# Centred pooling means: band products on TensorE replaced by running sums on VectorE, and output banks released half by half

## The chip, the cores and the metric

The kernel runs on the 8 cores of one Trainium2 chip, each core with two of the 16 batch entries, with no traffic between cores. The metric is the device time of the slowest core in microseconds, the median over runs. Engines: TensorE (PE, with its weight loads PEld), VectorE (DVE), ScalarE (ACT), GpSimd (POOL), SyncE (SP, which issues DMAs).

## The reference, cut to what matters

One layer over latent tokens x (16, 4096, 1024) and context tokens (16, 256, 1024). After RMSNorm and modulation one input projection gives pool x (512 columns), pool gate, q, k, v, attention gate and merge gates. Branch A pools; branch B is windowed grouped-query attention with context keys and a sink. Both are gated, projected, merged, and projected once more. The part that the change touches:

```python
POOL_WINDOWS = (2, 4, 8, 16)           # one window per channel group of 128
def pool_mixer(xa, pool_w, pool_scale):
    xg = xa.reshape(B, L, POOL_GROUPS, POOL_GC)
    csum = jnp.cumsum(xg.astype(jnp.float32), axis=1)
    P = jnp.concatenate([jnp.zeros_like(csum[:, :1]), csum], axis=1)
    for g, w in enumerate(POOL_WINDOWS):
        lo = jnp.clip(t - w // 2, 0, L)
        hi = jnp.clip(t + w // 2, 0, L)
        cnt = (hi - lo).astype(jnp.float32)[None, :, None]
        mean = (P[:, hi, g] - P[:, lo, g]) / cnt
        outs.append(mean - xg[:, :, g].astype(jnp.float32))
    y = jnp.einsum('bsgc,gcd->bsgd', pooled, pool_w).reshape(B, L, POOL_WIDTH)
    return y * pool_scale
...
y_a = pool_mixer(xa, pool_w, pool_scale) * jax.nn.silu(ga)
merged = g[..., :D_MODEL] * (y_a @ w_branch_a) + g[..., D_MODEL:] * (y_b @ w_branch_b)
return merged @ w_out
```

## The kernel before, in words

**Work.** A core walks through 2 x (2 context tiles + 32 latent tiles) of 128 tokens. L0, L1, L2 are the first latent tiles, which an opening written out by hand (down to the loop over k) interleaves with the loading of weights; from L3 on one loop over k does a latent tile per pass. The pool weights and pool_scale are folded into the xa columns of the input projection at the start (`fold`), so pooling is linear and comes after the projection.

**Order.** Each engine has a program of its own (`pe_program`, `act_program`, `dve_program`, `pool_program`, `sp_program`) in which the stages (kv, q, gb, out, xa_, pv, ga, pool, gm, A, B...) are called in an order written by hand. An engine executes in its program's order; between engines stand semaphores: `Sig` counts signals, `w.wait_ge(*d_pooled[k])` waits for the one of tile k. TensorE's order in a regular tile k: scores qk(k, 0, self/c0/c1); A(k-1, 0), B(k-1, 0); kv(k+1); A(k-1, 1), B(k-1, 1); q(k+1, 0), q(k+1, 1); three scores; gb(k, 0); out(k-1); xa_(k+1); pv(k, 0); scores prev and c0; gb(k, 1); scores c1 and next; ga(k); pool(k); gm(k, 0, 0); pv(k, 1); three more gm. So pool(k) is consumed by A(k, 0) at the head of the next pass. VectorE's order around it: fin(k-1), pv(k, 0) (denominators), gb(k, 1), pvfin(k, 0), ga(k), pool(k), norm_stat(k+2), pv(k, 1), pvfin(k, 1), modulate(k+2), then A(k, 0), B(k, 0) of the next pass.

**PSUM.** The eight banks are given out by `Banks`: `one` takes the bank that was taken longest ago, `pair` the pair, `hold` a pair that stays out of reach until `release`. With a bank goes the signal that empties it; whoever takes it next waits for that signal on TensorE. `hold` for out(k) sets `d_fin[k, 1]`, the second of fin's two VectorE instructions (L1348), for both banks of the pair.

**Projections.** `by_tokens` (L438) holds 128x128 of the tile's transposed h as weights and streams 512 columns of W: 8 matmuls, tokens on the partitions. `by_columns` (L446) holds W and streams the tile's 128 tokens: 32 matmuls, columns on the partitions; only ga uses it.

**Pooling before.** xa by tokens, evacuated by ScalarE (L935) into one of three ring buffers. pool (L571 to L594, matmuls at L579) takes xa of tiles k-1, k and k+1 as weights against a band matrix of 128 columns per group and two pieces of 8 columns at its edges: 12 matmuls, the result by columns in a bank. VectorE multiplies it by Ga (L1307) into `pooled`.

**Other lines the steps touch.** L551 pv; L535 scores; L605 A; L613 B; L628 out; L948 exponentials; L954, L960, L968 gates' tanh; L893, L899 norm of x on ScalarE; L1213 modulate; L1226, L1229 rope; L1282 pvfin; L1294 gb; L1298 ga; L1318 A; L1325 B; L1624 masks; L1636 Gbr. A line of `wait_ge` alone shows as L70.

Of the kernel before, what the change touches and what calls it, by code (L numbers as in the profile page):

```python
# [43 lines left out]
class Counting:  # L44
# [28 lines left out]
class Banks:  # L73
# [49 lines left out]
def band_tables():  # L123
    ss = np.arange(128)[:, None]
    tt = np.arange(128)[None, :]
    eye = (ss == tt).astype(np.float64)
    mid = np.zeros((128, 4, 128), np.float64)
    edge = np.zeros((128, 4, 4, 8), np.float64)
    for g, w in enumerate(POOL_WINDOWS):
        h = w // 2  # L130
        mid[:, g, :] = ((ss >= tt - h) & (ss < tt + h)) / w - eye
        lo = np.maximum(tt - h, 0)
        edge[:, g, 0, :] = (((ss >= lo) & (ss < tt + h)) / (tt + h - lo) - eye)[:, 0:8]
        hi = np.minimum(tt + h, 128)
        edge[:, g, 1, :] = (((ss >= tt - h) & (ss < hi)) / (hi - (tt - h)) - eye)[:, 120:128]
        edge[:, g, 2, :] = (((ss - 128 >= tt - h) & (ss - 128 < tt + h)) / w)[:, 0:8]
        edge[:, g, 3, :] = (((ss + 128 >= tt - h) & (ss + 128 < tt + h)) / w)[:, 120:128]
    return np.concatenate([mid.reshape(128, 512), edge.reshape(128, 128)], axis=1).astype(np.float32)


def build_program(L):
# [16 lines left out]
    band_d = din("band", [128, 640])  # L158
# [264 lines left out]
    def pe_program(e):  # L423
# [114 lines left out]
        def pv(k, p):  # L538
            j = bank["pv", k, p] = banks.hold((d_yb, (k, p)))
# [31 lines left out]
        def pool(k):  # L571
            j = bank["pool", k] = banks.one((d_pooled, (k,)))
            w.wait_ge(*band_in[0])
            w.wait_ge(*a_xa[k])
            if not last(k):
                w.wait_ge(*a_xa[k + 1])
            for g in range(4):
                def mm(kk, c0, c1, boff, start, stop):
                    return e.matmul(out=pb(j, g * 128 + c0, [[1, c1 - c0]]), lhsT=xa[kk % NR][:, g * 128:(g + 1) * 128],  # L579
                                    rhs=band[:, boff:boff + c1 - c0], start=start, stop=stop)  # L580
                mid, edge = g * 128, 512 + g * 32
                if first(k):
                    mm(k, 0, 8, edge, True, True)
                    mm(k, 8, 128, mid + 8, True, False)
                elif last(k):
                    mm(k, 120, 128, edge + 8, True, True)
                    mm(k, 0, 120, mid, True, False)
                else:
                    mm(k, 0, 128, mid, True, False)
                if not first(k):  # L590
                    end = mm(k - 1, 0, 8, edge + 16, False, last(k))
                if not last(k):
                    end = mm(k + 1, 120, 128, edge + 24, False, True)
            end.then_inc(*p_pool(k))  # L594

# [25 lines left out]
        def out(k):  # L621
            j = bank["out", k] = banks.hold((d_fin, (k, 1)))
# [143 lines left out]
        for k in range(L3, NW):  # L766
# [57 lines left out]
            pool(k)  # L824
# [1319 lines left out]
```

## Time and profile before

| | us |
|---|---|
| median of 3 runs | 2326.07 (2325.25 to 2434.07) |
| the profiled execution, own time | 2327.45 |
| its span (core 3, the slowest) | 2325.9 |
| spans of the eight cores | 2313.3 to 2325.9, clock 0.990 to 0.993 |

A "busy" share counts the time in which an engine executes. The chain of work is followed back from the last instruction; a piece of another engine in it is time in which TensorE stood still. A matmul's own duration (379 ns for 512 columns) is longer than the distance to the next one (216 ns), since they overlap; the chain's pieces count distances.

### The profile page before, as it was taken

The page shows a single profiled execution, that of the slowest core. Times are in us where ns is not written, and L with a number is a line of the kernel's source. Part 1 is how long each engine was busy: PE and PEld are TensorE (multiplying, and loading weights), DVE is VectorE, ACT ScalarE, POOL GpSimd, SP SyncE. Part 2 cuts the span into 40 slices and gives each one's busy share as a digit, 9 for nine tenths or more (in the row PEclk, how much of TensorE's full clock was granted, in tenths as well). Part 3 has the DMA queues.
Part 4 walks back from the last instruction along what each step waited for, and adds up shares of the span by engine and source line. Part 5 has one row for each costly group of instructions (what it writes and reads, how often), then busy time and mean ns, then how long its engine had stood idle before and what let it go on. Part 6 is the DMA issues. An engine that isn't in the chain of part 4 may idle for free.

```text
span 2325.9 us, 50724 instructions; the slowest of 8 cores (2313.3 to 2325.9 us)
## 1 busy us (share of the span) xinstructions
PE 2220.7 (95%) x17172; PEld 1106.7 (48%) x17172; DVE 933.6 (40%) x2326; ACT 1138.3 (49%) x1563; POOL 1002.5 (43%) x987
## 2 busy tenths in 40 slices
PE   5879999999999999999999999999999999999997
PEld 2443454445445445445444445445445445544543
DVE  1523434434444443443444444443443444444342
ACT  2433554455455445455445455455455445545552
POOL 1334445445445444444534445444444544544442
PEclk8999999999999999999999999999999999999999
DMA  9973222222222222222232222222232222223221
GB/s 250 208 104 100 74 66 65 69 70 59 67 70 61 65 74 60 65 74 67 64 81 78 64 70 61 65 73 65 67 69 70 59 67 70 61 65 74 63 58 35
DMA packets 315593, 177.20 MB, mean 76 GB/s; under 512 B 286416, under 2 KB 294736, under 8 KB 312528
## 3 DMA queue, kind: packets, MB, share of 16 engines
q1 hardware_dynamic: 312608, 152.83, 25.2%
q0 software_dynamic: 2736, 21.14, 5.3%
q8 instruction: 146, 2.39, 0.5%
q14 instruction: 103, 0.84, 0.1%
HBM read 89.50 MB, written 33.56 MB: 53 GB/s over the span
## 4 chain that ended last, share of the span: by engine, by line
PE 88%; DVE 3%; issue 2%; DMA 2%; ACT 2%; POOL 1%; SPq 1%; DVEq 0%; POOLq 0%; ACTq 0%
PE pball L438 46%; PE pball L628 9%; PE pball L613 9%; PE pball L551 6%; PE pball L535 5%; PE pball L446 5%; PE pball L605 5%; DVE s_mv L1348 2%; DMA s_hT<-s_xsb 1%; PE pball L464 1%; PE pball L579 1%; ACT s_xsb L893 1%; ACT s_PT L948 1%; SPq L1913 1%; DMA s_Wb<-w_mod 0%
## 5 line engine op out<-in xcount | busy, mean ns | idle before, releaser
L438 PE MATMUL pball<-s_W,s_hT 128*128 128x512 bf16 x5072 | 1175.7, 381 | 40.7 <-DVE s_mv L1348 32.0
L438 PEld LDWEIGHTS pball<-s_W,s_hT 128*128 128x128 bf16 x5072 | 478.4, 98 | 632.5 <-issue 100.4
L948 ACT ACTIVATE s_PT<-pball 128x1024 bf16<-128x1024 f32 x632 | 605.7, 1025 | 340.6 <-PE pball L535 340.3
L1624 POOL TENSOR_SCALAR_AFFINE_SELECT s_PT<-s_PT 128x1024 bf16<-128x1024 bf16 x248 | 267.7, 1091 | 67.9 <-ACT s_PT L948 67.9
L968 ACT ACTIVATE s_Tm<-pball 128x512 bf16<-128x512 f32 x252 | 150.5, 597 | 271.5 <-PE pball L438 266.3
L1607 POOL TENSOR_TENSOR s_krot<-s_rt 128x256 bf16<-128x256 f32 x63 | 45.6, 724 | 536.9 <-DVE s_rt L1229 536.9
L613 PE MATMUL pball<-s_Wb,s_ybT 128*128 128x512 bf16 x992 | 236.4, 381 | 0.1
L1213 DVE TENSOR_SCALAR s_hT<-s_hT,s_gs,s_sh 128x128 bf16<-128x128 bf16 x528 | 126.9, 315 | 260.0 <-DMA s_hT<-s_xsb 260.0
L628 PE MATMUL pball<-s_Wo,s_mgT 128*128 128x512 bf16 x1008 | 229.5, 381 | 0.7 <-DMA s_mgT<-s_yb 0.7
L1649 POOL TENSOR_TENSOR s_yb<-s_mu,s_mv 128x512 bf16<-128x512 f32 x124 | 157.1, 1267 | 131.9 <-DVE s_mv L1325 131.9
L1616 POOL TENSOR_TENSOR s_qrot<-s_rt 128x512 bf16<-128x512 f32 x125 | 158.3, 1266 | 109.3 <-DVE s_rt L1229 85.5
L551 PE MATMUL pball<-s_Vr,s_PT 128*128 128x65 bf16 x3008 | 174.4, 193 | 8.8 <-POOL s_PT L1624 5.0
L551 PEld LDWEIGHTS pball<-s_Vr,s_PT 128*128 128x128 bf16 x3008 | 165.8, 97 | 31.5 <-issue 9.9
L1294 DVE SCALAR_TENSOR_TENSOR s_Gb<-s_Gb,pball 128x512 bf16<-128x512 bf16 x124 | 85.4, 688 | 203.5 <-ACT s_Gb L954 203.5
L551 PE MATMUL pball<-s_vc,s_PT 128*128 128x65 bf16 x2048 | 162.6, 193 | 0.0
L628 PEld LDWEIGHTS pball<-s_Wo,s_mgT 128*128 128x128 bf16 x1008 | 98.9, 98 | 120.2 <-issue 3.1
L1226 DVE TENSOR_TENSOR s_rt<-pball,s_ropet 128x256 f32<-128x256 f32 x186 | 111.3, 598 | 111.4 <-POOL s_qrot L1616 95.7
L613 PEld LDWEIGHTS pball<-s_Wb,s_ybT 128*128 128x128 bf16 x992 | 97.4, 98 | 118.8 <-issue 3.2
L975 ACT ACTIVATE s_xsb<-pball 128x1024 bf16<-128x1024 f32 x64 | 65.6, 1024 | 172.7 <-PE pball L628 172.7
L1318 DVE SCALAR_TENSOR_TENSOR s_mu<-s_Tm,pball 128x512 f32<-128x512 bf16 x126 | 86.3, 685 | 158.3 <-POOL s_yb L1649 145.9
L1596 POOL TENSOR_TENSOR s_small<-s_small,s_mh 128x1 f32<-128x1 f32 x68 | 37.3, 548 | 251.2 <-DVE s_small L1193 251.2
L1636 POOL TENSOR_TENSOR s_Gbr<-s_Gb,s_small 128x512 f32<-128x512 bf16 x124 | 129.2, 1042 | 20.7 <-DVE s_small L1273 20.6
(142 smaller groups left out, 2187.6 us busy)
## 6 DMA issues: line engine op xcount, KB each, us to landing
s_xt<-x SPq DMA_DIRECT2D x66, 512.0 KB, 3.8
y<-s_xt SPq DMA_DIRECT2D x64, 512.0 KB, 2.6
s_W<-w_all POOLq DMA_DIRECT2D x10, 1024.0 KB, 20.3
s_W<-w_mod SPq DMA_DIRECT2D x2, 2048.0 KB, 27.4
s_ropet<-rope SPq DMA_DIRECT2D x63, 64.0 KB, 3.4
s_Wo<-w_all POOLq DMA_DIRECT2D x3, 1024.0 KB, 15.0
s_Wb<-w_mod SPq DMA_DIRECT2D x1, 2048.0 KB, 11.0
s_Wo<-w_mod SPq DMA_DIRECT2D x1, 2048.0 KB, 16.8
```

What stands on the lines that cost most here:

```text
L438: mm = e.matmul(out=pb(j), lhsT=hTs[hslot(k)][:, c * 128:(c + 1) * 128], rhs=W[:, blk, c, :], start=(c == 0), stop=(c == 7))
L446: mm = e.matmul(out=pb(j, c4 * 128, [[1, 128]]), lhsT=W[:, blk, c, c4 * 128:(c4 + 1) * 128], rhs=hTs[hslot(k)][:, c * 128:(c + 1) * 128], ...
L551: mm = e.matmul(out=pb(j, par * 512 + r * 128, [[1, 65]]), lhsT=PT[pt_at[k, p, name]][:, par, r * 128:(r + 1) * 128], rhs=vals, start=(ti ...
L613: mm = e.matmul(out=pb(j), lhsT=ybT_of(k)[:, c * 128:(c + 1) * 128], rhs=Wb[:, rd, c, :], start=(c == 0), stop=(c == 7))
L628: mm = e.matmul(out=pb(j, nb * 512), lhsT=mgT_of(k)[:, c * 128:(c + 1) * 128], rhs=Wo[:, nb, c, :], start=(c == 0), stop=(c == 7))
L948: e.activation(out=PTf[s], in_=pb(bank["sc", k, p, name], 0, [[1, 1024]]), func=AF.Exp, scale=0.125).then_inc(*a_exp(k, p, name))
L968: e.activation(out=Tm_of(k, half * 2 + rd), in_=pb(bank["gm", k, half, rd]), func=AF.Tanh, scale=0.5).then_inc(*a_gm(k, half, rd))
L1213: e.tensor_scalar(out=h, in0=h, scalar1=gs[:, c * 4 + j:c * 4 + j + 1], scalar2=sh[:, c * 4 + j:c * 4 + j + 1], op0=ALU.mult, op1=ALU.add) ...
L1616: e.tensor_tensor(out=qrot_of(k, nb), in0=ra[:], in1=rb[:], op=ALU.add).then_inc(*g_rope(k, nb))
L1624: e.affine_select(out=pt, in_=pt, pattern=[[0, 8], [-tri, 128]], compare_op=ALU.is_ge, fill=0.0, base=0, channel_multiplier=tri).then_inc( ...
L1636: e.tensor_tensor(out=view(Gbr, 0, [[256, 2], [64, 4], [1, 64]]), in0=view_of(Gb_of(k), p * 512, [[64, 2], [128, 4], [1, 64]]), in1=view(s ...
L1649: e.tensor_tensor(out=mg_of(k)[:, rd * 512:(rd + 1) * 512], in0=mu[:], in1=mv[:], op=ALU.add).then_inc(*g_mg(k, rd))
```

## The change

Pooling moves from TensorE to VectorE. xa is projected by columns (channels on the partitions, tokens along the free axis). ScalarE evacuates it into X, a buffer of 4 groups x 144 columns: 9 of the tile before, 128 of the tile, 7 of the tile after; two small copies fill the halos of X of k-1 and of k. VectorE makes each window sum as a running sum (one `tensor_tensor_scan` per group: add the element that enters, subtract the one that leaves, starting from a carry of the tile before), saves the last column as the next carry, subtracts window x token, and multiplies by Ga. The division by the window size goes into the folded weights; rows at the ends of the sequence are mended by a factor from a table. pool(k) leaves TensorE's program and moves in VectorE's loop from ahead of norm_stat(k+2) to behind pvfin(k, 1). Each bank of a pair gets a signal of its own: out's low bank `d_fin[k, 0]`, its high bank `d_fin[k, 1]`. The three band tables, the ring xa and the signal p_pool go; the opening's pool(L0), pool(L1), pool(L2) go on TensorE and stay where they are on VectorE. The diff, cut to its core, the banks and TensorE first:

```diff
-    def take(self, js, emptied):
-        self.n += 1
-        for j in js:
-            for sig, key in self.emptied[j]:
-                self.w.wait_ge(*sig[key])
-            self.taken[j], self.emptied[j] = self.n, emptied
-        return js[0]
+    def take(self, j, emptied):
+        for sig, key in self.emptied[j]:
+            self.w.wait_ge(*sig[key])
+        self.taken[j], self.emptied[j] = self.n, emptied
...
+    def pair(self, low, high):
         j = min((q for q in range(0, 8, 2) if not self.held & {q, q + 1}), key=lambda q: max(self.taken[q], self.taken[q + 1]))
+        self.n += 1
+        self.take(j, (low,))
+        self.take(j + 1, (high,))
+        return j
...
+    X = [sb(f"X{i}", [128, 4, 144], BF16) for i in range(2)]
+    S = sb("S", [128, 512], F32)
+    carry = sb("carry", [128, 4], F32)
+    edge = sb("edge", [128, 32], F32)
...
         def xa_(k):
-            j = bank["xa", k] = banks.one((a_xa, (k,)))
-            by_tokens(k, 3, j).then_inc(*p_xa(k))
+            j = bank["xa", k] = banks.one((a_xa, (k, "own") if first(k) else (k,)))
+            by_columns(k, 3, j).then_inc(*p_xa(k))
...
         def out(k):
-            j = bank["out", k] = banks.hold((d_fin, (k, 1)))
+            j = bank["out", k] = banks.hold((d_fin, (k, 0)), (d_fin, (k, 1)))
...
             if not last(k):
                 qT_(k + 1, 1)
                 ga(k)
-            pool(k)
             gm(k, 0, 0)
             pv(k, 1)
```

On ScalarE, xa's evacuation:

```diff
         def xa_(k):
+            j = bank["xa", k]
             w.wait_ge(*p_xa[k])
-            if k > L2:
-                w.wait_ge(*p_pool[user_after(ring_before(k))])
-            e.activation(out=xa[k % NR][:], in_=pb(bank["xa", k]), func=AF.Copy).then_inc(*a_xa(k))
+            if X_before(k) is not None:
+                w.wait_ge(*d_pooled[X_before(k)])
+            e.activation(out=X_of(k, 0, 4, 9, 128), in_=pb(j, 0, [[128, 4], [1, 128]]), func=AF.Copy).then_inc(*a_xa(k, "own"))
+            if not first(k):
+                e.activation(out=X_of(k - 1, 0, 4, 137, 7), in_=pb(j, 0, [[128, 4], [1, 7]]), func=AF.Copy)
+                w.wait_ge(*a_xa[k - 1, "own"])
+                e.activation(out=X_of(k, 0, 4, 0, 9), in_=X_of(k - 1, 0, 4, 128, 9), func=AF.Copy).then_inc(*a_xa(k))
```

On VectorE, pool and its place in the loop:

```diff
         def pool(k):
-            w.wait_ge(*p_pool[k])
+            w.wait_ge(*a_xa[k, "own"])
+            if not last(k):
+                w.wait_ge(*a_xa[k + 1])
...
+            for g in range(4):
+                h = POOL_WINDOWS[g] // 2
+                i = e.tensor_tensor_scan(out=S[:, g * 128:(g + 1) * 128], data0=X_of(k, g, 1, 9 + h - 1, 128), data1=X_of(k, g, 1, 9 - h - 1, 128),
+                                         initial=carry[:, g:g + 1], op0=ALU.add, op1=ALU.subtract)
+            i.then_inc(*d_scan(k, "sum"))
+            w.wait_ge(*d_scan[k, "sum"])
+            e.tensor_copy(out=carry[:], in_=view(S, 127, [[128, 4]])).then_inc(*d_carry(k, "last"))
+            w.wait_ge(*d_carry[k, "last"])
...
+            for g in range(4):
+                i = e.scalar_tensor_tensor(out=S[:, g * 128:(g + 1) * 128], in0=X_of(k, g, 1, 9, 128), scalar=-float(POOL_WINDOWS[g]),
+                                           in1=S[:, g * 128:(g + 1) * 128], op0=ALU.mult, op1=ALU.add)
+            i.then_inc(*d_scan(k, "less"))
+            w.wait_ge(*d_scan[k, "less"])
             w.wait_ge(*d_ga[k])
...
-            e.tensor_tensor(out=pooled_of(k), in0=pb(bank["pool", k]), in1=Ga[:], op=ALU.mult).then_inc(*d_pooled(k))
+            e.tensor_tensor(out=pooled_of(k), in0=S[:], in1=Ga[:], op=ALU.mult).then_inc(*d_pooled(k))
...
                 ga(k)
-            pool(k)
             norm_stat(k + 2)
             pv(k, 1)
             pvfin(k, 1)
+            pool(k)
             ybT_(k, 1)
```

On GpSimd, the halos at the ends of a sequence:

```diff
+        def xa_(k):
+            if first(k):
+                if k > L0:
+                    w.wait_ge(*d_pooled[k - 4])
+                e.memset(X_of(k, 0, 4, 0, 9), 0.0).then_inc(*g_halo(k))
+            elif last(k):
+                w.wait_ge(*d_pooled[k - 2])
+                e.memset(X_of(k, 0, 4, 137, 7), 0.0).then_inc(*g_halo(k))
```

For the first tile of a sequence pool(k) has a memset and three small reductions ahead of the scans, and for the first and last one multiplication of the edge columns by the table. One weight load of GpSimd (Wo's first half) waits for d_pooled[L2] and a_xa[L3] as well, since X of L2 lies in its space.

## Rows read from the trace of the kernel before

**Rows 1.** The page: busy time of each engine, the chain by engine

```profile
PE 2220.7 (95%) x17172; PEld 1106.7 (48%) x17172; DVE 933.6 (40%) x2326; ACT 1138.3 (49%) x1563; POOL 1002.5 (43%) x987
...
PE 88%; DVE 3%; issue 2%; DMA 2%; ACT 2%; POOL 1%; SPq 1%; DVEq 0%; POOLq 0%; ACTq 0%
```

**Rows 2.** The waits: who waited for whom: us in total, times, longest

```profile
PE pball L438 <- DVE s_mv L1348: 32.0, 59, 1.7
```

**Rows 3.** The chain in order of time, one tile: start us, us, what

```profile
1086.25 1.22 PE pball L551 x40
...
1090.37 0.54 PE pball L535 x4
1090.91 1.89 PE pball L446 x32
1092.80 0.40 PE pball L579 x12
...
1118.60 1.73 PE pball L438 x8
...
1121.67 0.75 DVE s_mv L1348
```

**Rows 4.** Timeline of VectorE, the same tile: start us, us, engine, line

```profile
1086.93 0.75 DVE L1348 SCALAR_TENSOR_TENSOR s_Gbr<-pball,s_small,s_gg 128x512 f32<-128x512 f32 x1 [0.88 <-POOL s_small L1655]
1087.60 0.74 DVE L1348 SCALAR_TENSOR_TENSOR s_mv<-pball,s_small,s_gg 128x512 f32<-128x512 f32 x1
...
1091.23 0.69 DVE L1294 SCALAR_TENSOR_TENSOR s_Gb<-s_Gb,pball 128x512 bf16<-128x512 bf16 x1 [2.51 <-ACT s_Gb L954]
1091.84 0.69 DVE L1282 TENSOR_TENSOR s_yb<-pball,s_Gbr 128x512 bf16<-128x512 f32 x1
1093.66 0.69 DVE L1298 SCALAR_TENSOR_TENSOR s_Ga<-s_Ga,pball 128x512 bf16<-128x512 bf16 x1 [1.14 <-ACT s_Ga L960]
1094.45 0.69 DVE L1307 TENSOR_TENSOR s_pooled<-pball,s_Ga 128x512 bf16<-128x512 f32 x1
1096.91 0.15 DVE L1193 TENSOR_SCALAR s_small<-s_small 128x1 f32<-128x1 f32 x1 [1.77 <-ACT s_xsb L893]
...
1098.93 0.69 DVE L1282 TENSOR_TENSOR s_yb<-pball,s_Gbr 128x512 bf16<-128x512 f32 x1 [1.45 <-POOL s_Gbr L1636]
1103.89 1.88 DVE L1213 TENSOR_SCALAR s_hT<-s_hT,s_gs,s_sh 128x128 bf16<-128x128 bf16 x8 [4.26 <-DMA s_hT<-s_xsb]
...
1106.87 0.42 DVE L1226 TENSOR_TENSOR s_rt<-pball,s_ropet 128x256 f32<-128x256 f32 x1
1107.21 0.48 DVE L1229 TENSOR_TENSOR s_rt<-pball,s_ropet 128x128 f32<-128x128 f32 x2
```

**Rows 5.** Timeline of TensorE, the same tile

```profile
1088.49 1.89 PE L438 MATMUL pball<-s_W,s_hT 128*128 128x512 bf16 x8 [0.49 <-DVE s_mv L1348]
...
1094.79 0.22 PE L551 MATMUL pball<-s_Vr,s_PT 128*128 128x65 bf16 x2
...
1102.02 1.04 PE L605 MATMUL pball<-s_Wa,s_pooled 128*128 128x512 bf16 x4
```

**Rows 6.** Timeline of ScalarE around xa's evacuation, and V's evacuation

```profile
1086.40 0.60 ACT L935 ACTIVATE s_xa<-pball 128x512 bf16<-128x512 f32 x1 [0.61 <-PE pball L438]
1087.88 1.94 ACT L948 ACTIVATE s_PT<-pball 128x1024 bf16<-128x1024 f32 x2 [0.89 <-PE pball L535]
...
1107.78 0.38 ACT L929 ACTIVATE s_Vr<-pball 128x256 bf16<-128x256 f32 x1 [2.95 <-DVE s_rt L1229]
```

**Rows 7.** The opening: timelines of VectorE, then ScalarE, around pool(L0)

```profile
127.16 0.69 DVE L1307 TENSOR_TENSOR s_xt<-pball,s_Ga 128x512 bf16<-128x512 f32 x1 [0.42 <-PE pball L579]
...
128.94 0.60 ACT L960 ACTIVATE s_Ga<-pball 128x512 bf16<-128x512 f32 x1 [1.33 <-PE pball L446]
```

**Rows 8.** The batch change: timelines of VectorE, then TensorE

```profile
1196.28 0.69 DVE L1282 TENSOR_TENSOR s_yb<-pball,s_Gbr 128x512 bf16<-128x512 f32 x1 [1.44 <-POOL s_Gbr L1636]
...
1198.28 1.03 PE L605 MATMUL pball<-s_Wa,s_pooled 128*128 128x512 bf16 x4
```

More of the change, by code:

```diff
@@ L120, in rope_tables, with edge_table @@
     return out.reshape(nt, 128, 128).astype(np.float32)
[L123 to L128, printed above, removed]
+def edge_table():
+    out = np.ones((4, 8), np.float32)
     for g, w in enumerate(POOL_WINDOWS):
         h = w // 2
[L131 to L138, printed above, removed]
+        out[g, 0:h] = w / (h + np.arange(h))
+    return out.reshape(1, 32)
 def build_program(L):
@@ L157, in build_program @@
     rope_d = din("rope", [NT, 128, 128])
-    band_d = din("band", [128, 640])
+    edge_d = din("edge", [1, 32])
     y_d = nc.dram_tensor("y", [BPC, L, D], F32, kind="ExternalOutput").ap()
@@ L304, in mgT_of, with X_of, X_before @@
         return own_mgT.get(k, flat(mgT, 1024))
+    def X_of(k, g0, n, off, size):
+        a = Wof[:, 3072:3648] if k == L2 else X[work[k][2] % 2][:]
+        return AP(a.tensor, a.offset + g0 * 144 + off, [list(a.ap[0])] + ([[144, n]] if n > 1 else []) + [[1, size]])
+    def X_before(k):
+        return {L0: None, L1: None, L2: None, L3: L1, L4: L0}.get(k, k - 4 if work[k][2] < 2 else k - 2)
     def Tm_of(k, t):
@@ L538, in pv @@
         def pv(k, p):
-            j = bank["pv", k, p] = banks.hold((d_yb, (k, p)))
+            j = bank["pv", k, p] = banks.hold((d_yb, (k, p)), (d_yb, (k, p)))
             names = [n for kk, pp, n in pt_at if (kk, pp) == (k, p)]
@@ L569, in ga @@
             by_columns(k, 6, j).then_inc(*p_ga(k))
[L571 to L594, printed above, removed]
         def gm(k, half, rd):
@@ L1300, in pool @@
         def pool(k):
-            w.wait_ge(*p_pool[k])
+            w.wait_ge(*a_xa[k, "own"])
+            if not last(k):
+                w.wait_ge(*a_xa[k + 1])
+            if first(k) or last(k):
+                w.wait_ge(*edge_in[0])
+                w.wait_ge(*g_halo[k])
+            if first(k):
+                e.memset(carry[:, 0:1], 0.0)
+                for g in range(1, 4):
+                    i = e.tensor_reduce(out=carry[:, g:g + 1], in_=X_of(k, g, 1, 9, POOL_WINDOWS[g] // 2 - 1), op=ALU.add, axis=mybir.AxisListType.X)
+                i.then_inc(*d_carry(k, "first"))
+                w.wait_ge(*d_carry[k, "first"])
+            else:
+                w.wait_ge(*d_carry[k - 1, "last"])
+            for g in range(4):
[6 more added lines that the diff above has]
+            w.wait_ge(*d_carry[k, "last"])
+            if first(k):
+                e.tensor_tensor(out=view(S, 0, [[128, 4], [1, 8]]), in0=view(S, 0, [[128, 4], [1, 8]]), in1=view(edge, 0, [[8, 4], [1, 8]]),
+                                op=ALU.mult).then_inc(*d_scan(k, "edge"))
+                w.wait_ge(*d_scan[k, "edge"])
+            if last(k):
+                e.tensor_tensor(out=view(S, 121, [[128, 4], [1, 7]]), in0=view(S, 121, [[128, 4], [1, 7]]), in1=view(edge, 7, [[8, 4], [-1, 7]]),
+                                op=ALU.mult).then_inc(*d_scan(k, "edge"))
+                w.wait_ge(*d_scan[k, "edge"])
+            for g in range(4):
+                i = e.scalar_tensor_tensor(out=S[:, g * 128:(g + 1) * 128], in0=X_of(k, g, 1, 9, 128), scalar=-float(POOL_WINDOWS[g]),
+                                           in1=S[:, g * 128:(g + 1) * 128], op0=ALU.mult, op1=ALU.add)
+            i.then_inc(*d_scan(k, "less"))
+            w.wait_ge(*d_scan[k, "less"])
             w.wait_ge(*d_ga[k])
@@ L1577, in wload, with edge_load @@
             e.dma_start(out=dst[i] if i in dst else W[:, i], in_=wall_d[i]).then_inc(*w_in[i](0))
-        def band_load():
-            e.dma_start(out=band[:], in_=band_d).then_inc(*band_in(0))
+        def edge_load():
+            e.dma_start(out=edge[:], in_=edge_d.partition_broadcast(128)).then_inc(*edge_in(0))
+        def xa_(k):
+            if first(k):
+                if k > L0:
[4 more added lines that the diff above has]
+                e.memset(X_of(k, 0, 4, 137, 7), 0.0).then_inc(*g_halo(k))
         def wmod_load(blk):
@@ L2106, in _prep_shared @@
         "rope": rope_tables(L),
-        "band": band_tables(),
+        "edge": edge_table(),
     }
```

51 lines of the change are left out of this document (28 added, 23 removed).

## The prediction

> **What bounds the kernel now.** I read the page first. TensorE is busy 95% of the span, every other engine under 50% [rows 1], at a mean granted clock of 0.99. The chain that ended last is 88% TensorE [rows 1]. So TensorE's own work sets the time, plus whatever makes it stop. The list of waits, read second, names one stop that comes back in nearly every tile: the query-gate product at L438 waits for the high half of the output's evacuation, DVE s_mv L1348, 59 times, 32.0 us in all [rows 2]. The chain in order of time, read third, gives one regular tile: from one L1348 wait (1087.60) to the next (1121.67) it is 34.07 us, and the chain leaves TensorE only there [rows 3, 4]. The timelines of VectorE and TensorE, read last, give the slot of each piece [rows 4, 5]; VectorE has a gap of 4.26 us ahead of L1213, where it waits for the transposed x [rows 4].
>
> The sum below is made against the profiled execution's own time, 2327.45 us: its span of 2325.9 and 1.55 around it, which the change does not touch.
>
> **The change, part by part (one regular tile; 59 of them, the count of [rows 2]).**
>
> *The band products go.* Twelve products at L579 take 0.40 us of the chain [rows 3]. TensorE is the bound, so -0.40.
>
> *xa by columns.* 32 products of 128 columns instead of 8 of 512: ga has that form already and takes 1.89 us, xa's group of eight (at 1118.60) 1.73 [rows 3]. So +0.16. It stands ahead of the L1348 wait, which I take into the next sum.
>
> *Each half of the output bank released by its own reader.* The query gate's second product takes, of the eight banks, the one taken longest ago. I went through the take order of one tile, with and without pool's bank: in both, it gets the low bank of out(k-1). Before, that bank waited for fin's second half, which ends at 1087.60 + 0.74 = 1088.34; TensorE starts 0.15 later, at 1088.49 [rows 4, 5]. The first half ends at 1086.93 + 0.75 = 1087.68, so the bank is free for TensorE at 1087.83. TensorE itself is done with its earlier work at 1087.47 plus 0.54 for four scores (the x4 group behind the gate) = 1088.01 [rows 3], and with the slower xa at 1088.17. So it starts at 1088.17 in place of 1088.49: -0.32, with the +0.16 of xa inside it. What comes next in line for banks then: the gate-a product takes the high bank (released 1088.34, wanted about 1090.6), and with pool's bank gone the second pv takes the banks of the first, the next scores those of the second, each free over a microsecond ahead. Nothing there.
>
> *ScalarE.* xa's evacuation (0.60 us at 1086.40) gets two small copies behind it, 28 and 36 elements wide. The nearest row is 0.38 for 256 columns; with 0.60 for 512, a column costs 0.22/256, so 28 to 36 of them take 0.38 - 0.19 = 0.2 [rows 6]. The next exponentials start at 1087.88 only, so 0.5 + 2 x 0.2 ends by about 1087.4, and with xa's 0.16 delay by 1087.5; the bank is wanted by the score c0 at 1087.9. Hidden: 0. With 0.38 each, the bank comes about 0.1 late in each tile: +6 us in all, kept for the range. From below it is 0, since ScalarE ahead of a waiting TensorE gives nothing back.
>
> *VectorE's pooling.* This is the large term. It moves behind the second pvfin (row 1098.93), so it can start one step later, 0.61 (the step from 1091.23 to 1091.84), at 1099.54 [rows 4]. It is four scans, a copy, four multiply-subtracts, and the product with Ga, each stage waiting for the one before. Prices from rows:
> - A step of a 512-wide two-input operation is 0.61, its last 0.69, so 0.09 of tail. Two 128-wide ones take 0.48: (0.48 - 0.09)/2 = 0.20 a step. A 256-wide one has a step of 0.34 (1106.87 to 1107.21) [rows 4].
> - A scalar read from memory adds 0.06: L1348's step is 0.67 against 0.61 [rows 4].
> - A dependent stage starts 0.10 after the end of the one before (ga to pooled, 1094.35 to 1094.45) [rows 4]. Tiny operations take 0.15 (1096.91).
> - A scan is in no row. As cheap as any 128-wide one it is 0.26 with its scalar; as dear as a 512-wide one 0.73. It reads two streams and needs each sum before it can start the next, so I take the row of double its width, which is also the next one above its own: 0.34 + 0.06 = 0.40.
>
> Length: scans 4 x 0.40 + 0.09 = 1.69; wait 0.10; copy 0.15; wait 0.10; four multiply-subtracts 4 x 0.20 + 0.09 = 0.89; wait 0.10; product 0.69. Sum 3.72 us. It ends at 1103.26, and TensorE can have it at 1103.41 (0.15 as above). VectorE's next work starts at 1103.89, when the transposed x has landed [rows 4], so in VectorE's own queue it is hidden. But TensorE wants the result for A(k, 0) at 1102.02 [rows 5]. So TensorE waits 1.39 us in each tile, where the old pooled (done at 1095.14) was never late. The distance from the second pvfin to A is 7.23 - 4.14 = 3.09 us, counted from pv's start at 1094.79 [rows 5], and pulling pv earlier moves both together: VectorE's chain from pv runs through ScalarE's square, the reciprocal and GpSimd's Gbr, none of which the change shortens.
>
> The Trainium skill bears on the scan's price (DVE: opcode table, instruction layouts, handler registers and perf-mode slots, section 6, Datapath and trigger behaviour): it says the built-in scan carries its result back through an earlier stage and runs at half throughput. No run here shows it yet. By that rule the value taken stands; by full throughput the sum would be the first rival's. Nothing above needs this paragraph.
>
> *What the wait at A pushes.* Queued behind A on TensorE is everything else of the tile. VectorE, GpSimd and the transposes of K, Q and the merged rows then meet a TensorE that is 1.4 us later. kv's product ends 1.4 later, so K's rope, rotation and transpose move by about 1.1, less than TensorE's own delay; the output product, which now follows its transposed input closely, gets slack. I add nothing.
>
> *The second halo copy, edge loads, GpSimd's memsets:* once per sequence end, under 1 us, hidden by its idle time.
>
> **Sum.** Per tile +1.39 - 0.32 - 0.40 = +0.67 us; times 59 = +39.5 us. Before the loop, VectorE's pool(L0) starts up to 0.4 ahead of the old 127.16, since it waits for no band product [rows 7], but is 3.72 + about 1.0 long (memset, three reductions, edge factor, each priced as the tiny row of 0.15 with its share of waits). ScalarE's gate for L1, at 128.94, waits for it till about 131.5, since both use Ga, and the next exponentials stand behind it in ScalarE's order [rows 7]: +2.6, and pool(L1) another 0.5. At the batch change A stands 2.0 us behind the pvfin (1196.28 to 1198.28 [rows 8]), 1.1 closer than in a tile: 2.5 of wait, less the tile's savings, +2. The last tile +1. In all +6. So 2327.45 + 39.5 + 6 = 2373.0 for the profiled execution; the median of the runs is 1.4 below it, so 2371.5, 2.0% above before. I round down for what the early part of the kernel saves in TensorE work (3 x 0.24): 2371.
>
> **Rivals.**
> 1. *The scan runs as fast as any other 128-wide operation* (0.26): pooling 3.16 us, the wait at A 0.83, per tile +0.11: 2327.45 + 6.5 + 5 - 1.4 = 2338. For it: every two-input row of VectorE costs its width. Against: none of them feeds its result back.
> 2. *Faster: the pooling fits in front of A.* TensorE's slot ends at 1102.02, so each us of pooling below 3.72 gives back as much; the kernel gets faster once it is under 3.72 - 0.67 = 3.05 us. If narrow pieces cost a quarter of a 512-wide one (0.15), it is 0.69 + 0.10 + 0.15 + 0.10 + 0.69 + 0.10 + 0.69 = 2.52: wait 0.19, per tile -0.53: -31 + 4 gives 2299. Hidden altogether, -0.72 x 59 = -42.5: 2284 at best. Against: the 0.20 step of 128-wide rows.
> 3. *The scan costs as much as a 512-wide row with its scalar* (0.73): pooling 5.04, wait 2.71, per tile +1.99, and it runs 0.7 into the modulation: 2327 + 117 + 8 = 2452.
> 4. *The freed half-bank gives nothing* (the change does not do what it says): another product than I traced takes it, or TensorE waits elsewhere. Then 0.32 of gain is gone: +0.99 x 59 + 6: 2390.
> 5. *The waits spread*: ScalarE's copies at 0.38, each stage's wait at 0.2 instead of 0.10, the kv chain late: +0.3 per tile: 2389.
>
> **Chances.** Forecast (pooling 3.5 to 4.0 us) 0.50; rival 1 0.16; rival 2 0.08; rival 3 0.07; rival 4 0.06; rival 5 0.13. This kernel's measurement tells about 2% from no change, and that edge, 2372.6, lies beside the forecast. Slower by over 2%: half of the forecast's, rivals 3 and 4, and most of 5: 0.47. Faster by over 2% (under 2279.5) needs more than rival 2 can give: 0.03. The rest, 0.50, within 2%. Range: from a little below rival 1 to beyond rivals 4 and 5, 2322 to 2408; it leaves out rivals 2 and 3.
>
> **What the profile after would show.** TensorE A (L605's successor) waiting for VectorE s_pooled some 60 times, about 1.4 us each, 80 us in all; the wait for L1348 from 32 us to under 5; TensorE's busy sum down by about 15 us; VectorE's up by about 3.0 x 64 = 190 us; scans of about 0.4 us each; the tile 34.7 us instead of 34.07. The prediction is wrong if the scans have a step of 0.26 or 0.7, if A does not wait, or if the wait at the query gate stays.

## The result, and the profile after

The changed kernel is slower: it takes 2355.4 us (2355.36 and 2355.51), the ratio to before is 1.0128 with a 95% interval of 1.0084 to 1.0172. In some executions of any kernel the cores of one die show a lower clock and take longer, and every comparison here leaves those out (two of the four of this kernel, 2557.28 and 2587.49 us). The forecast was 2371 us, +45; measured are +28 (2355.36 against 2327.45 in the profiled executions).

The page after: TensorE's busy sum fell by 29 us, and yet it holds only 71% of the chain, where it held 88% [rows 1]; VectorE's busy sum rose by 180 us. The forecast had 15 us less and 190 us more.

```profile
PE 2191.7 (93%) x17940; PEld 1155.2 (49%) x17940; DVE 1113.9 (47%) x2917; ACT 1148.3 (49%) x1687; POOL 1002.7 (43%) x991
...
PE 71%; DVE 11%; issue 6%; POOL 4%; ACT 4%; DMA 3%; DVEq 0%; POOLq 0%; ACTq 0%; SPq 0%
```

Here the other engines' share of the chain is not time in which TensorE stood still. In the tile shown below, the chain runs through ScalarE, GpSimd and VectorE from 1104.2 to 1112.6, and TensorE works for all of that time but the last 1.34 us: its own work is shorter there than the way from pv to the pooled tile.

The waits of the changed kernel (who waited for whom: us in total, times, longest):

```profile
PE pball L584 <- DVE s_pooled L1325: 85.8, 61, 2.6
```

L584 is A. It waits for the pooled tile 61 times, 1.41 us on average. The old wait of 59 tiles for fin's second half (32.0 us, [rows 2]) is in the list no more. So the shape is the one forecast: one stop goes, a larger one comes.

The timeline of VectorE in a regular tile after, which answers to [rows 4]:

```profile
1108.14 0.69 DVE L1265 TENSOR_TENSOR s_yb<-pball,s_Gbr 128x512 bf16<-128x512 f32 x1 [1.45 <-POOL s_Gbr L1665]
1108.74 1.60 DVE L1301 TENSOR_TENSOR_SCAN s_S<-s_X,s_carry 128x128 f32<-128x128 bf16 x4
1110.45 0.17 DVE L1305 COPY s_carry<-s_S 128x4 f32<-128x4 f32 x1
1110.72 0.90 DVE L1316 SCALAR_TENSOR_TENSOR s_S<-s_X,s_S 128x128 f32<-128x128 bf16 x4
1111.80 0.69 DVE L1325 TENSOR_TENSOR s_pooled<-s_S,s_Ga 128x512 bf16<-128x512 f32 x1 [0.17 <-DVE s_S L1316]
1113.10 1.88 DVE L1196 TENSOR_SCALAR s_hT<-s_hT,s_gs,s_sh 128x128 bf16<-128x128 bf16 x8 [0.61 <-DMA s_hT<-s_xsb]
```

Pooling runs from 1108.74 to 1112.49: 3.75 us, forecast 3.72. The second pvfin's step to it is 0.60, and TensorE starts A 0.14 after its end. GpSimd does nothing meanwhile: it ends a product at 1108.03, and its next row is

```profile
1118.44 0.72 POOL L1636 TENSOR_TENSOR s_krot<-s_rt 128x256 bf16<-128x256 f32 x1 [10.40 <-DVE s_rt L1212]
```

The timeline of TensorE over the same tile and the head of the next gate (the answer to [rows 5]):

```profile
1098.10 1.90 PE L442 MATMUL pball<-s_W,s_hT 128*128 128x512 bf16 x8
...
1100.47 1.96 PE L450 MATMUL pball<-s_hT,s_W 128*128 128x128 bf16 x32
1102.26 1.89 PE L442 MATMUL pball<-s_W,s_hT 128*128 128x512 bf16 x8
1103.99 0.22 PE L555 MATMUL pball<-s_Vr,s_PT 128*128 128x65 bf16 x2
...
1112.63 1.02 PE L584 MATMUL pball<-s_Wa,s_pooled 128*128 128x512 bf16 x4 [1.34 <-DVE s_pooled L1325]
...
1129.03 1.95 PE L450 MATMUL pball<-s_hT,s_W 128*128 128x128 bf16 x32
...
1132.66 1.90 PE L442 MATMUL pball<-s_W,s_hT 128*128 128x512 bf16 x8
```

Three more rows of the kernel before (the same view) let the distances be set side by side:

```profile
1084.36 1.89 PE L438 MATMUL pball<-s_W,s_hT 128*128 128x512 bf16 x8
...
1090.84 1.96 PE L446 MATMUL pball<-s_hT,s_W 128*128 128x128 bf16 x32
...
1093.07 1.89 PE L438 MATMUL pball<-s_W,s_hT 128*128 128x512 bf16 x8
```

| from ... to | before | after | difference | forecast |
|---|---|---|---|---|
| xa to the second query gate | 4.13 | 3.63 | -0.50 | -0.32 |
| gate to ga | 2.35 | 2.37 | +0.02 | 0 |
| ga to gm (pool between them before) | 2.23 | 1.79 | -0.44 | -0.40 |
| gm to pv(k, 1) | 1.72 | 1.73 | +0.01 | 0 |
| pv(k, 1) to A | 7.23 | 8.64 | +1.41 | +1.39 |
| A to the next xa | 16.41 | 16.40 | -0.01 | 0 |
| tile | 34.07 | 34.56 | +0.49 | +0.67 |

(1084.36 to 1088.49 is 4.13, and so on; 16.41 and 16.40 are the rest of each tile.) On average a tile lost a little less than the regular one. From the first to the last regular A of the first batch there are 26 tiles:

```profile
243.81 1.04 PE L605 MATMUL pball<-s_Wa,s_pooled 128*128 128x512 bf16 x4
...
1136.09 1.04 PE L605 MATMUL pball<-s_Wa,s_pooled 128*128 128x512 bf16 x4
```

```profile
245.11 1.02 PE L584 MATMUL pball<-s_Wa,s_pooled 128*128 128x512 bf16 x4 [1.28 <-DVE s_pooled L1325]
...
1147.20 1.02 PE L584 MATMUL pball<-s_Wa,s_pooled 128*128 128x512 bf16 x4 [1.35 <-DVE s_pooled L1325]
```

892.28 us before, 902.09 after: 34.32 and 34.70 a tile, +0.38. With the second batch alike, that is some 22 of the 27.0 us by which the span grew (2352.9 against 2325.9). The other 5, forecast as 6, are the opening (+1.3 at the first of these rows), the batch change and the end.

### The profile page after: what moved, and what is told of

The parts are those of the page before. It is cut to its first block, busy times and chain, and to the rows that moved or that the text cites. A ratio compares the mean times of both kernels' runs of the same rounds, so it can differ in the third digit from the quotient of the medians.

```text
span 2352.9 us, 53253 instructions; the slowest of 8 cores (2342.6 to 2352.9 us)
## 1 busy us (share of the span) xinstructions
PE 2191.7 (93%) x17940; PEld 1155.2 (49%) x17940; DVE 1113.9 (47%) x2917; ACT 1148.3 (49%) x1687; POOL 1002.7 (43%) x991
## 4 chain that ended last, share of the span: by engine, by line
PE 71%; DVE 11%; issue 6%; POOL 4%; ACT 4%; DMA 3%; DVEq 0%; POOLq 0%; ACTq 0%; SPq 0%
PE pball L442 28%; PE pball L450 9%; PE pball L607 9%; PE pball L592 9%; PE pball L584 5%; PE pball L539 5%; DVE s_S L1301 4%; PE pball L555 3%; ACT s_xsb L868 3%; POOL s_Gbr L1665 3%; DVE s_S L1316 2%; DMA gg_scr<-s_mu 2%; DVE s_pooled L1325 2%; PE pball L468 1%; POOL s_small L1625 1%
## 5 line engine op out<-in xcount | busy, mean ns | idle before, releaser
L442 PE MATMUL pball<-s_W,s_hT 128*128 128x512 bf16 x4568 | 1054.7, 381 | 9.2 <-DVE s_hT L1196 6.6
L442 PEld LDWEIGHTS pball<-s_W,s_hT 128*128 128x128 bf16 x4568 | 430.4, 98 | 536.3 <-issue 61.1
L450 PE MATMUL pball<-s_hT,s_W 128*128 128x128 bf16 x4032 | 247.7, 220 | 0.0
L450 PEld LDWEIGHTS pball<-s_hT,s_W 128*128 128x128 bf16 x4032 | 231.8, 98 | 30.8 <-issue 16.7
L584 PE MATMUL pball<-s_Wa,s_pooled 128*128 128x512 bf16 x496 | 127.1, 378 | 89.0 <-DVE s_pooled L1325 85.8
L904 ACT ACTIVATE s_Vr<-pball 128x256 bf16<-128x256 f32 x64 | 24.6, 384 | 274.1 <-DVE s_rt L1212 270.4
```

The lines of the kernel that those rows point to most:

```text
L442: mm = e.matmul(out=pb(j), lhsT=hTs[hslot(k)][:, c * 128:(c + 1) * 128], rhs=W[:, blk, c, :], start=(c == 0), stop=(c == 7))
L450: mm = e.matmul(out=pb(j, c4 * 128, [[1, 128]]), lhsT=W[:, blk, c, c4 * 128:(c4 + 1) * 128], rhs=hTs[hslot(k)][:, c * 128:(c + 1) * 128], ...
L584: mm = e.matmul(out=pb(j), lhsT=pooled_of(k)[:, c * 128:(c + 1) * 128], rhs=Wa[:, c, rd * 512:(rd + 1) * 512], start=(c == 0), stop=(c == 3))
```

## The experiments

The theory: the wait at A is VectorE's pooling, one for one, and costs 1.41 us a tile; the released half-bank gives 0.5 and the band products 0.44 back. The rivals: VectorE's three more microseconds cost time wherever they stand; or A is late for another reason.

**Only the half-banks (e1_halves_alone).** The kernel before, with the new `take`, `pair` and `hold`, and

```diff
-            j = bank["out", k] = banks.hold((d_fin, (k, 1)))
+            j = bank["out", k] = banks.hold((d_fin, (k, 0)), (d_fin, (k, 1)))
```

> The kernel before with one part of the change: each bank of a pair is released by its own reader, the rest as it was (band products on TensorE, xa by tokens, pool ahead of norm_stat on VectorE). Theory: the stop of 0.49 us at the query gate in each regular tile goes whole, since the first half of fin ends 0.66 us ahead of the second; with the start-up of the stopped group that is 0.55 us per tile (in the changed kernel the distance from xa to the gate fell from 4.12 to 3.63 us while xa grew by 0.06). 59 x 0.55 = 32 us: 2294 us, ratio to before 0.986. Rival 1 (another product takes the freed bank, or TensorE waits elsewhere, for instance for the masks or the score banks): 2320 to 2326, ratio 1.0. Rival 2 (part of the gain comes only together with the shorter bank order): in between, 2305 to 2315.

Measured: 2290.7 us, ratio 0.9852 (0.9835 to 0.9869), 35 us off where the theory had 32; both rivals miss. The wait for fin's second half is gone from TensorE's list (7 waits for its first half, 3.3 us in all, are there instead). The bookkeeping of the banks alone is thus a version that beats both kernels.

**The changed kernel without it (e2_halves_joined).** `hold((d_fin, (k, 1)), (d_fin, (k, 1)))`.

> The changed kernel with out's two banks both released by fin's second half again. Theory: the query gate, which starts at 1098.10 in the trace, can start at 1098.44 + 0.15 = 1098.59 only, so the stop comes back with 0.49 us per tile and adds to the wait at A, because A's wait is counted from pv(k, 1), which stands behind the gate: 59 x 0.45 to 0.49 = +27 to 29 us, 2382 to 2385 us, ratio to before 1.024 to 1.026, and A waits the same 1.35 us. Rival: the two waits overlap (VectorE's pooling is what TensorE waits for in the end, and a stop ahead of it is absorbed): time unchanged at 2355, and A's wait shorter by what the gate's wait is longer.

Measured: 2382.5 us, ratio 1.0249 (1.0229 to 1.0269). TensorE's waits:

```profile
PE pball L584 <- DVE s_pooled L1325: 85.7, 61, 2.6
...
PE pball L442 <- DVE s_mv L1366: 28.3, 59, 1.8
```

The two stops add, and the rival is out; the wait at A is the same 1.40 us. It is counted from pv(k, 1), and all that stands ahead of pv moves it along.

**Plain adds for the scans (e3_plain_adds).**

```diff
-                i = e.tensor_tensor_scan(out=S[:, ...], data0=X_of(...), data1=X_of(...), initial=carry[:, g:g + 1], ...)
+                i = e.scalar_tensor_tensor(out=S[:, ...], in0=X_of(...), scalar=carry[:, g:g + 1], in1=X_of(...), ...)
```

> The changed kernel with each of the four scans replaced by one ordinary three-operand instruction of the same shape, scalar and buffers. It leaves out the running sum. Theory (the wait at A is VectorE's pooling, one for one): a scan's step is 0.38 us in the trace (1.61 for four), a 128-wide step with a scalar from memory some 0.26, so pooling is 0.45 to 0.5 us shorter, A's wait falls from 1.35 to about 0.87, 59 x 0.48 = 28 us: 2327 us, ratio 1.000. Rival (A is late for another reason, for instance the transposed yb or VectorE's other work): time within 5 us of 2355, ratio 1.012.

Measured: 2325.3 and 2326.5 us. VectorE, then TensorE's wait:

```profile
1093.68 1.13 DVE L1301 SCALAR_TENSOR_TENSOR s_S<-s_X,s_carry 128x128 f32<-128x128 bf16 x4
```

```profile
PE pball L584 <- DVE s_pooled L1325: 57.1, 60, 2.2
```

Four adds take 1.13 us where four scans took 1.60, and the wait at A falls to 0.95 each. That is 0.47 us shorter, with 0.46 us less waiting: 59 x 0.47 = 28 us against 30 measured: one for one. With the 0.09 of tail taken off, the step of a scan is 0.38 and that of an add 0.26. The first rival of the prediction had priced a scan at 0.26, which is what the add costs; with that price the kernel takes 2326 us, not the rival's 2338.

**Pooling in VectorE's gaps (e4_pool_in_gaps).** In VectorE's loop:

```diff
                 pv(k, 0)
+                pool_sum(k)
                 gb(k, 1)
...
             pvfin(k, 0)
+            pool_less(k)
...
                 ga(k)
+            pool_gate(k)
             norm_stat(k + 2)
...
-            pool(k)
```

> The changed kernel with pool(k) of VectorE's loop cut in three and put where VectorE idles: the scans and the carry behind the first denominators (idle 2.03 us there in the trace, needed 1.9), the multiply-subtracts behind the first pvfin (idle 1.01, needed 0.9), the product with Ga right behind ga (idle 2.19, needed 0.7). The same instructions. Theory: the work is hidden, A is no longer waited for, and what is left is the gain of the other parts: 1.41 us off each tile (34.56 to 33.15), 59 x 1.41 = 83 us: 2272 us, ratio to before 0.977; TensorE busy over 96%. Rival (the loss is VectorE's load of 3 us more per tile, wherever it stands: the wait turns up at the query gate, at pv or at the rotated keys): 2320 to 2355, with a new VectorE wait of about 1 us per tile on TensorE's list.

Measured: 2523.4 us, ratio 1.0853 (1.0835 to 1.0872). Both readings miss by far. The timeline of VectorE in this kernel:

```profile
1131.74 4.36 DVE L1306 TENSOR_TENSOR_SCAN s_S<-s_X,s_carry 128x128 f32<-128x128 bf16 x4
1136.20 0.81 DVE L1310 COPY s_carry<-s_S 128x4 f32<-128x4 f32 x1
1137.54 0.69 DVE L1277 SCALAR_TENSOR_TENSOR s_Gb<-s_Gb,pball 128x512 bf16<-128x512 bf16 x1 [0.53 <-DVE s_carry L1310]
...
1138.75 0.88 DVE L1323 SCALAR_TENSOR_TENSOR s_S<-s_X,s_S 128x128 f32<-128x128 bf16 x4
```

The same four scans take 4.36 us instead of 1.60, and a copy of four columns 0.81 instead of 0.17. GpSimd's timeline at that time:

```profile
1130.93 1.26 POOL L1703 TENSOR_TENSOR s_xt<-s_xt,s_Gbr 128x512 f32<-128x512 f32 x1 [1.08 <-DVE s_Gbr L1375]
1132.16 1.38 POOL L1703 TENSOR_TENSOR s_xt<-s_xt,s_mv 128x512 f32<-128x512 f32 x1
1133.50 1.16 POOL L1677 TENSOR_TENSOR s_Gbr<-s_Gb,s_small 128x512 f32<-128x512 bf16 x1
1134.62 2.37 POOL L1665 TENSOR_SCALAR_AFFINE_SELECT s_PT<-s_PT 128x1024 bf16<-128x1024 bf16 x2
```

GpSimd works from 1130.93 to 1136.99 without a gap, and the slow pieces end with it; the multiply-subtracts at 1138.75, with GpSimd idle, are as fast as ever. In the changed kernel GpSimd is idle from 1108.03 on while the scans run. The slow scans and the slow copy hold back gb, which stands behind them, and with it the bank that TensorE wants next (TensorE's waits, the row of this tile, then busy time and granted clock by stretch: us, then PE, PEld, DVE, ACT, POOL, PEclk, DMA share, GB/s):

```profile
PE pball L442 <- DVE s_Gb L1277: 152.7, 59, 2.9
```

```profile
1138.37 3.31 PE L442 MATMUL pball<-s_W,s_hT 128*128 128x512 bf16 x8 [2.94 <-DVE s_Gb L1277]
```

```profile
1138.30:1141.80 3.50, 3.43 (x18) 1.40 (x19) 2.62 (x7) 0.00 (x0) 0.00 (x0) 0.57 0.27 62
1141.80:1145.00 3.20, 3.20 (x48) 2.00 (x44) 0.47 (x3) 1.87 (x4) 1.00 (x2) 1.00 0.07 15
```

TensorE stands still for 2.94 us here and 2.59 on average (152.7 / 59), and then the granted clock is 0.57 for 3.5 us, close to the lower of its two levels (1.2 GHz): eight products take 3.31 us instead of 1.89. About 1.5 us per tile are lost after the wait, on top of it.

**Is it the scan or GpSimd? (e10_adds_in_gaps).** e4 with e3's adds.

> e4 with each scan replaced by one ordinary three-operand instruction of the same shape, scalar and buffers, in e4's place beside GpSimd's work. It leaves out the running sum. Theory 1 (any VectorE instruction that has both tensors in SBUF is held up by GpSimd's work): the four adds, 1.13 us with GpSimd idle, take 3 us or more, the query gate's second operand is late by 1 to 2 us, 2400 to 2480 us. Theory 2 (the scan alone is held up, for instance since it reads its own result back): the four adds take 1.1 to 1.3 us and the time is 2265 to 2285 us.

Measured: 2502.9 us, ratio 1.0755 (1.0739 to 1.0771). The timeline of VectorE:

```profile
1121.80 4.03 DVE L1306 SCALAR_TENSOR_TENSOR s_S<-s_X,s_carry 128x128 f32<-128x128 bf16 x4
1125.93 0.95 DVE L1310 COPY s_carry<-s_S 128x4 f32<-128x4 f32 x1
```

Ordinary adds, 1.13 us in e3, take 4.03 here: theory 1. It is not the scan. The time came out 23 us above the stated range; the range had left out the clock, which I take for the reason. The GPSIMD Engine Reference of the Trainium skill (section 1, Specifications) says that GpSimd's SBUF interfaces are shared with VectorE, with contention for VectorE instructions that have two SBUF inputs or run in a 2-port mode. By that rule the scans and adds, with two inputs in SBUF, are hit; the traces agree, with 1.60 us against 4.36 and 1.13 against 4.03. The copy has one input only, so that it would have to run in a 2-port mode; it went from 0.17 to 0.81, but no run here shows its mode.

Not every VectorE instruction is hit. The reciprocal of e4, SBUF to SBUF with one input, takes 0.20 us in the middle of GpSimd's work, as it does without it:

```profile
1131.62 0.20 DVE L1256 RECIPROCAL s_small<-s_small 128x8 f32<-128x8 f32 x1
```

Nor are those with one operand in PSUM: in the kernel before, gb's L1294 takes 0.69 us at 1091.23 [rows 4], while GpSimd works from 1090.27 to 1092.36, and so it does in e4 with GpSimd idle.

**The scans where both are idle (e9_scans_early).**

```diff
                 ga(k)
+            pool_sum(k)
             norm_stat(k + 2)
             pv(k, 1)
             pvfin(k, 1)
-            pool(k)
+            pool_less(k)
+            pool_gate(k)
```

> The changed kernel with VectorE's pool(k) cut in two: scans and carry right behind ga (VectorE idles 2.19 us there, GpSimd 2.68 us, the part needs 1.9), multiply-subtracts and the product with Ga behind the second pvfin as in the changed kernel. The same instructions as in e4. Theory (what stretched the scans in e4 is GpSimd at work on SBUF at the same time, 1.61 us becoming 4.36; what costs time in the changed kernel is only that pooling ends behind A's turn): four scans take 1.6 us here, pooled is ready about 1.8 us earlier than in the changed kernel, A (1.41 us late there) does not wait, tile 33.15 us, 59 x 1.41 = 83 us less: 2272 us, ratio to before 0.977. Rival 1 (the scans of e4 were slow because of their place behind the denominators or of what they read, not because of GpSimd): scans again over 2.5 us, 2300 us or more. Rival 2 (VectorE's three more microseconds cost time wherever they stand): 2320 or more.

Measured: 2279.8 us, ratio 0.9792 (0.9776 to 0.9809). The timeline of VectorE, then of TensorE:

```profile
1106.45 1.61 DVE L1306 TENSOR_TENSOR_SCAN s_S<-s_X,s_carry 128x128 f32<-128x128 bf16 x4
...
1112.42 0.69 DVE L1334 TENSOR_TENSOR s_pooled<-s_S,s_Ga 128x512 bf16<-128x512 f32 x1 [0.17 <-DVE s_S L1323]
```

```profile
1100.71 1.90 PE L442 MATMUL pball<-s_W,s_hT 128*128 128x512 bf16 x8
...
1113.84 1.04 PE L584 MATMUL pball<-s_Wa,s_pooled 128*128 128x512 bf16 x4
...
1133.91 1.90 PE L442 MATMUL pball<-s_W,s_hT 128*128 128x512 bf16 x8
```

The scans are fast again, with GpSimd idle beside them:

```profile
1109.09 0.55 POOL L1636 TENSOR_TENSOR s_small<-s_small,s_mh 128x1 f32<-128x1 f32 x1 [2.68 <-DVE s_small L1176]
```

Pooled is ready at 1113.11, A starts at 1113.84 without a wait, and the tile is 33.20 us. The same instructions on every engine as in e4, 244 us apart. Both rivals fall: neither the instructions nor VectorE's load costs much where they stand well.

The place in the order is out as a cause too. At the batch change of this same kernel GpSimd is at work while the first two of the four scans run (VectorE, then GpSimd):

```profile
1166.42 3.56 DVE L1306 TENSOR_TENSOR_SCAN s_S<-s_X,s_carry 128x128 f32<-128x128 bf16 x4
```

```profile
1166.33 2.61 POOL L1702 TENSOR_TENSOR s_xt<-s_xt,s_rt 128x512 f32<-128x512 f32 x2
```

One by one these scans take 1.46, 1.43, 0.45 and 0.45 us, and the third starts at 1169.15, just after GpSimd's work ends at 1168.94.

In place of the expected 2272 it is 2280. Over the 26 tiles counted above, the average tile fell from 34.70 to 33.42, by 1.28 and not by 1.41, and 59 x 0.13 is these 8 us. It is lost between A and the next xa, in small stops of TensorE ahead of kv that the wait at A had covered (more on them below).

**The whole of pool in its old place (e8_pool_whole_early).** `pool(k)` ahead of `norm_stat(k + 2)` again.

> The changed kernel with VectorE's whole pool(k) back in its old place, ahead of norm_stat(k+2). Theory: GpSimd is idle from 1103.8 on, so the scans take 1.6 us and pooled is ready long before A; but norm_stat, the second denominators and pvfin come 1.56 us later (1107.67 instead of 1106.11), the transposed yb lands at about 1112.8 where B, without A's wait, is due at 1112.1: TensorE waits 0.75 us at B instead of 1.41 at A, tile 33.9 us, 2316 us, ratio 0.996. Rival (the delay also reaches the transposed x, K's rotation and the merge): more than 2330.

Measured: 2361.0 us, ratio 1.0140 (1.0124 to 1.0155). The rival is right, my waiting place wrong. TensorE's waits:

```profile
PE pball L442 <- DVE s_hT L1196: 61.6, 61, 2.8
...
PE pball L592 <- DMA s_ybT<-s_yb: 12.8, 10, 2.2
```

The delay reaches the transposed x through norm_stat, GpSimd and the transposes, and kv(k+1) waits for the modulated h. B's wait is there only 10 times.

**kv ahead of A (e6_kv_before_A).** On TensorE only:

```diff
+            if not last(k):
+                kv(k + 1)
+                kT_(k + 1)
             if prior:
                 A(k - 1, 0)
                 B(k - 1, 0)
```

> The changed kernel with TensorE's kv(k+1) moved ahead of A(k-1, 0) and B(k-1, 0); VectorE is as in the changed kernel. Theory: kv's 1.73 us cover A's lateness of 1.41, so A does not wait and each tile loses 1.41 us: 2272 us, ratio 0.977. Rival (the pooling's length is on a chain of its own, pv to pooled to B to mg to out, so TensorE waits later, at B or at out): 2290 to 2355, with the wait at L607 or at A again.

(The same lines go from behind B.) Measured: 2527.5 us, ratio 1.0856 (1.0840 to 1.0872), a miss of theory and rival. I had taken h of k+1 as long ready. VectorE's row at 1113.10 above modulates just this h, and kv stood 2.1 us behind it only because A and B came first. TensorE in e6, and its stretch by stretch:

```profile
1114.05 2.73 PE L442 MATMUL pball<-s_W,s_hT 128*128 128x512 bf16 x8 [2.15 <-DVE s_hT L1196]
1116.57 1.91 PE L584 MATMUL pball<-s_Wa,s_pooled 128*128 128x512 bf16 x4
```

```profile
1114.00:1118.50 4.50, 4.45 (x13) 1.75 (x14) 1.46 (x7) 0.64 (x1) 0.00 (x0) 0.62 0.32 120
```

Again the clock follows: after 2.15 us of standing still 0.62 are granted for 4.5 us, while the 1.34 us at A in the changed kernel cost no clock (A's four take 1.02, and the stretch behind the wait is granted 1.00):

```profile
1112.60:1117.00 4.40, 4.37 (x21) 2.04 (x22) 3.08 (x10) 1.43 (x2) 0.00 (x0) 1.00 0.41 134
```

**What is left of the gate term (e11_early_joined, e12_early_tokens, e13_early_again).** e9 with both of out's banks on fin's second half; e9 with `by_tokens(k, 3, j)` for xa; e9 itself, on one chip.

> e9 with out's two banks both released by fin's second half. Theory: in a kernel without A's wait the query gate's stop costs the same 0.49 us per tile, as a distance from xa to the gate of 4.12 instead of 3.63: 59 x 0.49 = +29 us on e9, about 2308 us, ratio to before 0.992 (e9 0.979). Rival (part of it is absorbed by slack elsewhere): under 2298 us.

> e9 with xa projected by tokens (8 products of 512 columns) instead of by columns (32 of 128); what lies in X is then transposed wrongly, so this leaves the pooling's meaning out and keeps every instruction but these. Theory from the changed kernel's trace (from xa's start to pv's start 1.79 us by columns, 1.73 by tokens): 0.06 us per tile, 59 x 0.06 = 3.5 us less than e9 in the same call. Rival (the prediction's 0.16 per tile, from the chain's 1.89 for ga): 9.4 us less.

> e9 once more, beside e11 and e12 on the same chip, for their differences and for the ratio of the best version to before: 0.979, 2278 to 2281 us.

Measured: e11 0.9911 (0.9897 to 0.9926), e12 0.9787 (0.9774 to 0.9800), e13 0.9795 (0.9779 to 0.9811). The half-banks are worth 0.0116 x 2325.65 = 27 us in e9 too. e12 lies 0.0008 below e13, 2 us; the intervals overlap, so the times favour 3.5 us over 9.4 but do not settle it. The trace of e12 does, for the distance from xa to pv:

```profile
1091.36 1.89 PE L442 MATMUL pball<-s_W,s_hT 128*128 128x512 bf16 x8
1093.08 0.19 PE L555 MATMUL pball<-s_Vr,s_PT 128*128 128x65 bf16 x1
```

1.72 us by tokens; by columns it is 1130.25 to 1132.03 in e9's trace, 1.78: 0.06 a tile.

## Why the prediction was right and wrong

- **What bounds, and the one repeated stop.** Right (e1, e2).
- **A's wait, +1.39.** Right: 1.41. The mechanism held (e3), and so did the length, 3.75 against 3.72, though in part by luck: the scans took 0.09 less than the forecast 1.69, and the waits between the stages 0.09 more (0.11, 0.10 and 0.18 in place of 0.10 each). The scan was in no row of before, and the row of double its width was a good neighbour: a step of 0.38 against 0.40. The DVE: opcode table, instruction layouts, handler registers and perf-mode slots of the Trainium skill (section 6, Datapath and trigger behaviour) says that the built-in scan runs at half throughput. The traces agree: a scan's step is 0.12 above an add's, 0.38 against 0.26, where 128 more columns cost 0.14 (a 256-wide step less a 128-wide one, 0.34 - 0.20 [rows 4]).
- **The gate term, -0.32: this step failed.** It measured -0.50. The cost of xa by columns, +0.16, was taken from a piece of the chain (1.89 for ga) against another piece (1.73). In the timeline ga's group takes 1.80 from its start to the next group's (1090.84 to 1092.64): the chain's piece was too long for this use. From xa's start to pv's start it is 1.79 by columns and 1.73 by tokens, 0.06 more (e12). And TensorE was ready for the gate 0.08 earlier than the same kind of sum said. 59 x 0.18 = 10.6 of the 17 us by which the forecast was too high.
- **What A's wait pushes, 0: this step failed too, in the average tile.** In the regular tile it is right (16.40 and 16.41). Averaged over the 26 tiles, the way from A to the next xa is 16.62 before and 16.50 after, and over the second batch 16.53 and 16.41: 0.12 less, 59 x 0.12 = 7, the rest of the 17. I had multiplied one regular tile of 34.07 by 59, while the average was 34.32, small stops of TensorE included. Most of what fell away stood ahead of kv, which waits for the modulated h: over 57 tiles the distances from B to kv were 4.2 us above their median in all before, 0.4 after, and 9.0 in e9, where A does not wait. So the wait at A covers stops that come behind it. The stop at the gate has little part in this: it averaged 0.54 (32.0 / 59) against 0.49 in the regular tile.
- **The band products, -0.40.** Right: -0.44.
- **ScalarE, 0.** Right: the small copies take 0.19 and 0.24 us, 1097.38 at the latest, ahead of the exponentials at 1098.05.
- **Edges, +6.** Right in sum (5), though the opening took 1.3 and not 3.1.

The prediction had the kernel faster from 3.05 us of pooling down. With 3.28 us (e3) it takes as long as the kernel before, so that the point lies near 3.28; most of the difference is the gate term's 0.18.

The prices of the pooling rested on a condition that the prediction did not name: GpSimd idle. It held in the new place by luck (GpSimd is idle there for ten microseconds). In e4's place four scans took 4.36 us and the copy 0.81, and the sum would have been wrong by over 3 us a tile.

## What to carry to other kernels

Work moved off the bounding engine is free only if it also ends before its reader's turn: the distance from the start of the last thing it stands behind to that turn, 3.09 us here, less the step of that thing (0.60) and the hand-over (0.14 to 0.15), leaves 2.3 us as the limit, and its own length above that comes back one for one (3.75 gives 1.41). Take costs of order changes from start-to-start distances of like neighbours, not from the pieces of the chain, and multiply the average tile, not the regular one. Before placing VectorE work with both inputs in SBUF, look at GpSimd's timeline; and test each part of a bundled change alone, since here the bank bookkeeping gave 35 us alone and the rest of the change costs 57 alone (e2).

## What the runs showed of the hardware

- VectorE's instructions with two inputs in SBUF are held up by GpSimd's work: four scans 1.60 us alone and 4.36 beside it, four adds 1.13 and 4.03; so is a four-column copy in SBUF, 0.17 and 0.81. The reciprocal (one input in SBUF, 0.20) and gb (one of its inputs in PSUM, 0.69) take the same beside it. GpSimd's own instructions lose little (1.16 us in e4 against 1.04 for the same instruction in the changed kernel).
- After TensorE stood still for 2.15 us (e6) or 2.94 us (e4), the granted clock was about 0.6 for the next 3.5 to 4.5 us; after 1.34 us it stayed at full. The length of the stop alone does not settle it: behind one stop of 2.63 us at A in the changed kernel (1210.68) 1.00 was granted too. What else decides was not tried.
